# RMS norms summed by token quarters, a spread by selecting matmuls, and a new order around the norms, in a two-block transformer kernel

### What is the reference?

```python
def _rmsnorm(x, g):                       # also on the 768 and 256 latents of the MLA
    inv = lax.rsqrt(jnp.mean(xf * xf, axis=-1, keepdims=True) + EPS)
    return (xf * inv) * g
# first block
h = _rmsnorm(x, g_mix) * (1 + sc1) + sh1
x = x + gt1 * _hybrid_mixer(h, ...)       # dilated attention and MLA (norms of c_q and c_kv inside)
h = _rmsnorm(x, g_ffn) * (1 + sc2) + sh2
x = x + gt2 * ((silu(h @ w_gate) * (h @ w_up)) @ w_down)
x = _rmsnorm(x, g_final)
# second block, layers 0 and 1
hx = modulate(x, norm1_g[i], sh1, sc1)    # RMS norm, gain, scale and shift
hc = modulate(ctx, norm1_g[i], csh1, csc1)
px_all = hx @ w_in[i]; kvc = hc @ w_in[i][:, K_OFF:]
qx, kx, kc = rms_norm(each head of 128, q_norm_g or k_norm_g)
... attention, Fourier and pool mixers ... ; x_new = x + g1 * ox
x_new = x_new + g2 * expert_choice_ffn(modulate(x_new, norm2_g[i], sh2, sc2), 16 experts)
if not last: the same for ctx
```

### What does the change do?

- Norm sums: a chunk's tokens are cut in four quarters, and four matmuls with 32 columns of ones put each quarter's sums in a column group of its own (32 partitions) of one bank, a quarter as wide. ScalarE takes the root (mean and epsilon by its scale and bias) straight from the bank, and VectorE the reciprocal, both a quarter as wide. Four matmuls with one column of the identity, repeated 128 times, as weights then spread each quarter's values over all 128 partitions into another bank, from which VectorE scales the chunks.
- The last norm of the first block and the first of the second share sums: ScalarE squares x and x times the gain, both are summed after the down projection, and the second norm's root is computed from the two sums. Its output is scaled from x directly; the last norm of the first block is applied to x afterwards.
- The context's first norm is moved: in layer 0 into the FFN of the first block, in layer 1 between tiles of the input projection.
- The down projection ends bank by bank: its last two weight tiles (four steps) are taken for one bank after another.
- The norms of q and k heads put sums of several units into three banks; their spreads stand before the last tile of the input projection.
- Expert loop of layer 1: the gather stands between the gate and the up product.

```diff
+            def root(stage, n, cnt):                      # ScalarE
+                act.wait_ge(*me.full(stage))
+                b = me.bank(stage)
+                act.activation(rs(n), b[:, 0:n // 4], ACT.Sqrt, bias=eps[:, 0:1], scale=1.0 / (cnt * P)).then_inc(
+                    me.freed(stage), 1)
...
+            for c in range(DC):                           # ScalarE, after the down projection
+                act.wait_ge(*me.read("down", c))
+                act.activation(h1(c), x1(c), ACT.Square).then_inc(S["sq_ready"], 1)
+                g = PCOL["g_final"] + c
+                act.activation(SQG[:, c, :], x1(c), ACT.Square, scale=pcol[:, g:g + 1]).then_inc(S["sq_ready"], 1)
+            act.wait_ge(*me.next("sum_ready"))
+            act.activation(inv[:, 0:2 * P], inv[:, 0:2 * P], ACT.Sqrt, scale=1.0 / D).then_inc(S["inv_ready"], 1)
+            shift(DC, lambda c: mod2[:, 0, 0, 0, c:c + 1], h1, "h_ready")
...
-            def mean_square(bankname, n, width, iv):      # VectorE
-                v.tensor_scalar(iv, b[:, 0:n], 1.0 / width, EPS, ALU.mult, ALU.add).then_inc(me.freed(bankname), 1)
-            def inverse(bankname, iv):
-                v.reciprocal(iv, iv).then_inc(S["ms_ready"], 1)
+            def inverse(stage, n):
+                dve.wait_ge(*me.read(stage))
+                v.reciprocal(rs(n), rs(n)).then_inc(S["ms_ready"], 1)
+            def scale(bankname, n, cnt, src, a, dst, sig):
+                dve.wait_ge(*me.full(bankname))
+                b = me.bank(bankname)
                 for c in range(cnt):
-                    v.scalar_tensor_tensor(dst(c), src(c), a(c), iv, ALU.mult, ALU.mult).then_inc(me.signs(sig), 1)
+                    v.scalar_tensor_tensor(dst(c), src(c), a(c), b[:, 0:n], ALU.mult, ALU.mult).then_inc(me.signs(sig), 1)
...
+            scale((0, "n1xb"), T, DC, x1, lambda c: ac2[:, 0, 0, 0, c:c + 1], h1, "scaled")
+            scale("nfb", T, DC, x1, lambda c: pcol[:, PCOL["g_final"] + c:PCOL["g_final"] + c + 1], x1, "x_ready")
...
                         for s in sets:                    # VectorE, expert loop of layer 1
                             w = SET[s]["w"]
+                            take_gather(e)
                             dve.wait_ge(*me.read((i, e, "G", s)))
                             dve.wait_ge(*me.full((i, e, "U", s)))
...
-                        take_gather(e)
...
-            def norm(stage, n, cnt, sq):                  # TensorE
-                    last = mm(b[:, 0:n], ones[:, 0:P], sq(c), c == 0, c == cnt - 1)
+            def sums(stage, n, cnt, sq):
+                for c in range(cnt):
+                    pe.wait_ge(*me.next("sq_ready"))
+                    last = by_quarters(me.bank(stage)[:, 0:n // 4], sq(c), c == 0, c == cnt - 1)
+            def by_quarters(o, sq, start, stop):
+                w = sq.shape[-1] // 4
+                for j in range(4):
+                    last = mm(o[32 * j:32 * j + 32, :], ones[:, 0:32], sq[:, w * j:w * j + w], start, stop)
+                return last
+            def spread(stage, i, n, part):
+                b = me.bank(stage, i)
+                w = n // 4
+                for j in range(4):
+                    last = mm(b[:, w * j:w * j + w], ident[:, 32 * j:32 * j + 1].to_broadcast([P, P]), part[:, 0:w], True, True)
+            def norm(stage, n, cnt, sq, to):
+                sums(stage, n, cnt, sq)
+                pe.wait_ge(*me.next("ms_ready"))
+                spread(to, 0, n, rs(n))
...
-            norm("nq", T, 6, lambda c: SQ6[:, c, :])
+            sums("nq", T, 6, lambda c: SQ6[:, c, :])
             dense((("kr", 0), 0), w, 0, ROPE, h1, o=lambda b: b[NOPE:QK, :])
-            norm("nkv", T, 2, lambda c: SQ6[:, c, :])
+            pe.wait_ge(*me.next("ms_ready"))
+            spread("nqb", 0, T, rs(T))
+            sums("nkv", T, 2, lambda c: SQ6[:, c, :])
             mm(b[NOPE:QK, :], perm[NOPE:QK, NOPE:QK], KRT[NOPE:QK, 0, :], True, True).then_inc(me.fills("krr"), 1)
+            pe.wait_ge(*me.next("ms_ready"))
+            spread("nkvb", 0, T, rs(T))
...
+                if t == 6:                                # in the FFN
+                    sums((0, "n1c"), C, DC, hc)
+                if t == 7:
+                    pe.wait_ge(*me.next("ms_ready"))
+                    spread((0, "n1cb"), 0, C, rs(C))
...
+            ends = [tile("down", 2, D, t), tile("down", 2, D, t + 1)]
+            for c in range(DC):
+                for k in range(4):
+                    last = mm(banks[c][:, :], ends[k // 2][:, k % 2, c * P:(c + 1) * P], ACTF[:, 2 * t + k, :],
+                              False, k == 3)
+                last.then_inc(me.fills("down", c), 1)
+            for c in range(DC):
+                for k, sq in enumerate((h1(c), SQG[:, c, :])):
+                    pe.wait_ge(*me.next("sq_ready"))
+                    last = by_quarters(me.bank("nf", k)[:, 0:P], sq, c == 0, c == DC - 1)
+            pe.wait_ge(*me.next("ms_ready"))
+            spread((0, "n1xb"), 0, T, inv[:, 0:P])
...
-                            mm(b[:, 0:n], ones[:, 0:P], SQB[:, ch, a0:a0 + n], True, True).then_inc(
-                                me.fills((i, "qkn"), k), 1)
+                            last = by_quarters(me.bank((i, "qkn"), k)[:, c0:c0 + w], SQB[:, ch, a0:a0 + n], True, True)
...
+                pe.wait_ge(*me.next("ms_ready", 3))
+                for u, (ch, a0, n) in enumerate(qk_units(i)):
+                    k, c0, w = stat_at(u, i)
+                    spread((i, "qknb"), u, n, RSB[k][:, c0:c0 + w])
                 w = tile((i, "in", 5), DC, 256)
...
                         expert_product(e, 0, "G", xs, lambda s: [((i, 1 - e, "XT", s), 0, e == 0)])
+                        gather(e)
                         expert_product(e, 1, "U", xs, lambda s: ())
-                        gather(e)
                         turn(e, "XT", "XG")
                         turn(e, "T", "U")
```

More of the change, by code:

```diff
@@ L161, in plan @@
     r.add(("kr", 0)); b.add(("kr", 0)); side("kr", 0)
+    b.add("nqb")
     b.add("nkv")
     b.add("krr")
+    b.add("nkvb")
     for t in range(4):
@@ L181, in plan @@
         b.add(("ffn", t), 4)
-    r.add("down", FC // 2); b.add("down", DC)
-    b.add("nf")
+        if t == 6:
+            b.add((0, "n1c"))
+        if t == 7:
+            b.add((0, "n1cb"))
+    r.add("down", FC // 2)
+    b.add("down", DC)
+    b.add("nf", 2)
     for i in range(LAYERS):
         sets = SETS[i]
-        b.add((i, "n1x")); b.add((i, "n1c"))
+        if i:
+            b.add((i, "n1x"))
+        b.add((i, "n1xb"))
         for t in IN_ORDER:
             if t == 1:
-                b.add((i, "qkn"), len(qk_units(i)))
+                b.add((i, "qkn"), 3)
+            if t == 5:
+                b.add((i, "qknb"), len(qk_units(i)))
+            if i == 0 and t == 3:
+                b.add("nfb")
+            if i and t == 3:
+                b.add((i, "n1c"))
+            if i and t == 4:
+                b.add((i, "n1cb"))
             r.add((i, "in", t))
@@ L205, in plan @@
             b.add((i, "n2" + s))
+        for s in sets:
+            b.add((i, "n2" + s + "b"))
         na = AC if i == 0 else TC
@@ L243, in plan @@
             r.add((i, e, "w"), 12)
-            for m in ("G", "U"):
-                for s in sets:
-                    b.add((i, e, m, s))
+            b.add((i, e, "G", "x"))
             gather(e)
+            b.add((i, e, "U", "x"))
             turn(e)
@@ L261, in plan, with stat_at, stat_widths @@
     return b, r
+def stat_at(u, i):
+    ch, a0, n = qk_units(i)[u]
+    if a0 == 0:
+        return ch // 4, ch % 4 * P, P
+    return 2, [v for v in qk_units(i) if v[1]].index((ch, a0, n)) * (C // 4), C // 4
+def stat_widths(i):
+    return [4 * P, (HQ + HKV - 4) * P, sum(1 for v in qk_units(i) if v[1]) * (C // 4)]
 def qk_units(i):
@@ L530, in build @@
         PD = wv(13824 + 2 * (ZX + ZC), 2, A)
-        SQB, INVB = wv(9216, 6, A), wv(13824, 6, A)
+        SQB = wv(9216, 6, A)
+        RSB = [W[:, 13824 + 512 * k:13824 + 512 * (k + 1)] for k in range(3)]
+        SQG = wv(13312, DC, T)
         SQX = wv(9216, DC, A)
@@ L769, in norm, with squares, shift @@
             def norm(*streams):
[L772 to L778, removed]
-                    if b is not None:
-                        for c in range(cnt):
-                            act.wait_ge(*me.next("scaled"))
-                            act.activation(dst(c), dst(c), ACT.Identity, bias=b(c)).then_inc(S["h_ready"], 1)
+                for n, cnt, src, sq, stage, b, dst, stands in streams:
+                    squares(cnt, src, sq, stands)
+                for n, cnt, src, sq, stage, b, dst, stands in streams:
+                    root(stage, n, cnt)
+                for n, cnt, src, sq, stage, b, dst, stands in streams:
+                    if b is not None:
+                        shift(cnt, b, dst, "h_ready")
+            def squares(cnt, src, sq, stands):
```

(122 more changed lines are left out.)

110 lines of the change are left out of this document (62 added, 48 removed).

### What did one profiled run look like?

How to read it: one execution, slowest core, us unless ns; L and a number is a source line. 1 busy time by engine, 2 the same in 40 slices (tenths; PEclk the granted TensorE clock), 3 DMA queues, 4 the chain that set the end, 5 groups by cost and what they waited for, 6 DMA issues and landing times.

```text
span 2935.1 us, 28899 instructions
## 1 busy us (share of the span) xinstructions
PE 2743.3 (93%) x11796; PEld 1264.3 (43%) x11796; DVE 959.1 (33%) x1691; ACT 466.0 (16%) x970; POOL 107.4 (4%) x109
## 2 busy tenths in 40 slices
PE   7999889999999998999978999999899979999999
PEld 3543354444444444555543444444445533333333
DVE  6435531048774004276151000000127442222222
ACT  2131130001000003115131111111222321111111
POOL 1000000000000000000001111111000000000000
PEclk9899999999999999999998999999999989999999
DMA  8503403054566320111037999999712037999996
GB/s 315 185 18 117 139 1 110 17 186 172 217 240 230 129 86 29 36 48 39 29 122 278 400 399 394 397 399 401 248 43 72 15 129 303 411 415 400 412 414 247
DMA packets 155847, 604.67 MB, mean 206 GB/s; under 512 B 12080, under 2 KB 80304, under 8 KB 97344
## 3 DMA queue, kind: packets, MB, share of 16 engines
q1 hardware_dynamic: 144624, 574.52, 50.2%
q0 software_dynamic: 9696, 25.33, 3.1%
q10 hardware_dynamic: 1456, 3.86, 0.4%
HBM read 592.12 MB, written 14.70 MB: 207 GB/s over the span
## 4 chain that ended last, share of the span: by engine, by line
PE 71%; issue 14%; DMA 7%; DVE 6%; ACT 2%; POOL 0%; SPq 0%; POOLq 0%; DVEq 0%; ACTq 0%
PE ps L1589 69%; DMA expert_sums_x<-W 5%; ACT W L794 1%; DVE stat L1180 1%; DVE inv L1065 1%; PE ps L2113 1%; DVE W L1542 0%; ACT W L807 0%; DVE W L1345 0%; DMA ring<-in_w_in 0%; PE ps L1697 0%; PE ps L1595 0%; PE ps L2070 0%; DVE stat L1178 0%; DMA h_rows_c<-W 0%
## 5 line engine op out<-in xcount | busy, mean ns | idle before, releaser
L1589 PE MATMUL ps<-HT,ring 128*128 128x512 f32 (+1 forms) x2128 | 860.3, 566 | 24.7 <-ACT HT L782 21.1
L1589 PE MATMUL ps<-W 128*64 128x512 f32 (+7 forms) x3000 | 612.5, 506 | 35.7 <-ACT W L807 20.3
L1589 PEld LDWEIGHTS ps<-HT,ring 128*128 128x128 f32 x2128 | 406.2, 191 | 474.7 <-issue 461.3
L1589 PE MATMUL ps<-ring,W 128*64 128x512 f32 (+3 forms) x3168 | 469.0, 492 | 4.9 <-issue 2.6
L1589 PEld LDWEIGHTS ps<-W 128*64 128x64 f32 (+4 forms) x3000 | 242.9, 139 | 358.4 <-issue 322.2
L1589 PE MATMUL ps<-W,ring 128*128 128x512 f32 (+2 forms) x736 | 322.2, 596 | 10.4 <-DMA ring<-in_w_in 5.4
L1589 PEld LDWEIGHTS ps<-ring,W 128*64 128x64 f32 (+2 forms) x3168 | 171.4, 126 | 284.4 <-issue 255.4
L1021 DVE CUSTOM_DVE_ANT_0 prods<-ring,cond,pcol 128x1024 f32<-128x1024 f32 x208 | 267.0, 1283 | 29.5 <-DMA ring<-in_ada_w 13.8
L1589 PEld LDWEIGHTS ps<-W,ring 128*128 128x128 f32 (+2 forms) x736 | 136.0, 185 | 193.5 <-issue 190.4
L1299 DVE SCALAR_TENSOR_TENSOR XC<-ps,mod,XC 128x512 f32<-128x512 f32 (+1 forms) x128 | 90.6, 716 | 356.8 <-PE ps L1589 323.2
L1472 DVE TENSOR_TENSOR W<-ps,W 128x512 f32<-128x512 f32 (+1 forms) x32 | 17.9, 558 | 521.1 <-PE ps L1589 521.1
(11 more groups left out here) (203 smaller groups left out, 1477.8 us busy)
## 6 DMA issues: line engine op xcount, KB each, us to landing
ring<-in_w_gate SPq DMA_DIRECT2D x139, 1024.0 KB, 9.7
ring<-in_w_up SPq DMA_DIRECT2D x75, 1024.0 KB, 9.3
W<-in_w_up SPq DMA_DIRECT2D x64, 1024.0 KB
W<-in_w_down SPq DMA_DIRECT2D x64, 1024.0 KB, 7.4
HT<-in_w_down SPq DMA_DIRECT2D x64, 1024.0 KB, 10.2
ring<-in_ada_w SPq DMA_DIRECT2D x48, 1024.0 KB, 8.0
ring<-in_w_in SPq DMA_DIRECT2D x30, 1024.0 KB, 7.6
ring<-in_w_ada_rest SPq DMA_DIRECT2D x16, 1024.0 KB, 6.7
```

The lines of the kernel that those rows point to most:

```text
L1589: ins = nc.tensor.matmul(o, l, r, start=start, stop=stop)
```

### How long did it take before?

| | |
|---|---|
| median of 3 runs | 2927.23 us (2927.1 to 2928.31) |
| profiled execution | 2936.95 us, span 2935.1 us |
| TensorE matmul busy | 2743.3 us (93%) |
| TensorE weight load busy (overlaps) | 1264.3 us (43%) |
| VectorE busy | 959.1 us (33%) |
| ScalarE busy | 466.0 us (16%) |
| GpSimd busy | 107.4 us (4%) |
| mean granted TensorE clock | 0.972 of full |
| DMA | 604.67 MB, 206 GB/s in the mean; 405 GB/s and a share of 0.98 from 2455 to 2900 us (expert loop of layer 1) |

### What was expected?

TensorE, 93% busy, was taken to set the end, by adding squares itself or waiting for the norm's small steps; gains less the costs of spreads came to about 51 us, so 2876 us, between 2859 and 2895.

### Faster or slower?

Change in run time: -1.5%.

| | before | after |
|---|---|---|
| median | 2927.77 us | 2883.52 us |
| ratio (95% interval) | | 0.9853 (0.9838 to 0.9867) |
| span of the profiled execution | 2935.1 us | 2881.4 us |
| mean granted TensorE clock | 0.972 | 0.980 |

The change makes the kernel 44.3 us, 1.5%, faster. The two profiles differ by 53.7 us, mostly since the profiled execution of before was one of those (2937 us against 2927) in which the clock was low for a stretch that the change doesn't touch, so the table of stages further down takes another kernel as its reference.

What follows compares the result with a forecast made beforehand.

Steps and rivals of the forecast that it cites:

- first norm, up to the first attention: The kernel's first norm: its cheaper sums and small steps were to give 5 us.
- latent norms and MLA, up to the third wait for a weight tile: The latent norms were to cost 1 us, since the second spread waits behind six scalings.
- norm before the FFN: This norm loses about 4 us of sums and 2.5 of small steps, to be won back; one of three, together 19.
- FFN, down, two norms, context norm: Pause after down falls from 30 us to about 11, with some 3.5 us put into FFN and projection: 15.5 us gained.
- head norms, layer 0: Norms of q and k heads in layer 0, where TensorE waited: 4 us won.
- norms before the experts, layer 0: Layer 0's norm before the experts was to give 4 us.
- experts of layer 0, norm at layer 1's input: The norm at layer 1's input loses about 4 us of sums and 2.5 of small steps, to be won back.
- head norms, layer 1: Norms of q and k heads in layer 1: 3.5 us lost to spreads.
- norm before the experts, layer 1: Layer 1's norm before its experts loses about 4 us of sums and 2.5 of small steps, to be won back.
- gather ahead of the up product: Layer 1's expert loop: VectorE's copy is hidden, a wait on the product's multiplication remains; 0.55 us times 16 experts, 8.5 gained.
- 30 us to about 11: Between the down matmuls and the first normed chunk, shared sums and the moved context norm shorten TensorE's 30 us to about 11.
- The context's sums and the spread for the first block's last norm: Work that the sharing and the moved context norm put into FFN and projection, some 3.5 us.

### Why was the prediction right, and where its steps missed?

**The main cause, and it was named rightly.** The prediction said that TensorE's own sums and its pauses for the norm's small steps set the time, and that both shrink: 2876 us, against 2883.5 measured. A chunk of 512 tokens costs TensorE 0.22 us instead of 0.86, as four column groups run side by side (eight records of 128 columns that use the whole width, those of a spread, take 0.89 us from their start to the next matmul, at full clock), and all sums 30.5 us instead of 90.8. The run that took each sum four times over, and so gave TensorE's time back with all else kept, measured 2953.6 us, 70 us more, with 17 us of gaps of another kind in it. With the later norms' reciprocals 1.9 us longer, of the 2.4 that each had become shorter, it was 2900.4 us, 17 us more. So the cheap sums are the main cause, and the narrower reciprocal comes second; together they are worth more than the 44.3 us measured, since the spreads take some of it back. The Trainium skill's page "TensorEngine Tiling (Array Packing)", section "Theoretical Speedup", gives up to four times where a small dimension is at most 32 (here the 32 columns of ones); this trace agrees, with 0.22 us against 0.86.

**The nearness of the total is partly luck.** Stage by stage (the table below) five stages fell short of their price by 19.9 us together, and 12.0 us came back in four others, 3.4 of them in a stretch that was put at nothing.

**What pays it back.** The spreads are new TensorE work of about 37 us, and they carry a wait of their own. A balance of the two profiles: sums 60.3 us less, spreads 37.2 more, waits for norms 35.2 us instead of 50.4, waits in the last expert loop 6.8 instead of 13.6; together 45.1 us less, of the 53.7 by which the profiles differ. It leaves out the waits for weight tiles (6.7 us more) and the clock (7.9 us less in the first attention, 3.4 in layer 0's); some 4 us stay unaccounted for.

By stages, with the kernel that had only the gather moved as the reference (from its trace and the changed kernel's; in the last stage the loop in the trace of the kernel before and in the changed one's, 492.48 and 487.19 us):

| stretch | predicted, us gained | measured |
|---|---|---|
| first norm, up to the first attention | 5 | -2.0 |
| latent norms and MLA, up to the third wait for a weight tile | -1 | -2.9 |
| norm before the FFN | 6.5 | 0.8 |
| FFN, down, two norms, context norm | 15.5 | 19.4 |
| head norms, layer 0 | 4 | 1.9 |
| layer 0 attention (not changed) | 0 | 3.4 |
| norms before the experts, layer 0 | 4 | 6.8 |
| experts of layer 0, norm at layer 1's input | 6.5 | 8.4 |
| head norms, layer 1 | -3.5 | -3.5 |
| norm before the experts, layer 1 | 6.5 | 6.3 |
| gather ahead of the up product | 8.5 | 5.3 |

The measured column adds up to 43.9 us, the predicted one to 52; the prediction took 19 for three times 6.5.

**First norm, "gives 5": wrong, it lost 2.** The first normed chunk was ready 4.3 us sooner (21.1 us against 25.4). But the projection behind it needs weight tiles that land when the DMA queues get to them: the first made TensorE wait 3.5 us, and the second landed near 42 us, with the first norm early or late. The first attention then began at 116.1 us in the changed kernel, and at 113.4 and 114.1 us in two kernels whose first norm was later; in all five traces with the early norm it began at 114.6 us or after. The prediction credited the norm's own time and had not asked when the second tile lands. From the second tile to the first attention the changed kernel took 74.2 us and the reference 71.3; in the 10 us behind the tile the granted clock was 0.71 in the one and 1.00 in the other, which is the likeliest reason for the loss (argued from the traces, not tried apart).

**Norm before the FFN, 6.5: mis-sized.** In the changed kernel the root is done at 650.6 us, but VectorE first works through four products for the conditioning vectors, queued ahead:

```profile
648.18 1.27 DVE L1099 CUSTOM_DVE_ANT_0 prods<-ring,cond,pcol 128x1024 f32<-128x1024 f32 x1
...
652.16 1.28 DVE L1099 CUSTOM_DVE_ANT_0 prods<-ring,cond,pcol 128x1024 f32<-128x1024 f32 x1
...
653.49 0.95 DVE L1143 RECIPROCAL inv<-inv 128x128 f32<-128x128 f32 x1
654.50 2.08 PE L1683 MATMUL ps<-inv,ident 128*128 128x128 f32 x8 [5.09 <-DVE inv L1143]
```

TensorE stands 5.09 us, of which 2.9 are for them (650.6 to 653.5). Before the change the same products hid behind 7 us of sums. From the end of the output projection to the FFN the pause went from 13.64 to 10.85 us, a gain of 2.8; 2.0 us of that were lost ahead of it, 1.6 in the output projection, at a granted clock of 0.83 in 10 us, so that the stage gained 0.8.

**The pause between down and input projection, "30 us to about 11": 9.3.** The mechanism held. Undoing the sharing alone brought the pause to 17.4 us, so sharing gives 8.1 us of the 20.7; undoing the bank-by-bank end alone gave 10.6 us, so that part is worth 1.25; what is left, 11.3 us, goes to the narrower norm, the context's norm moved away and what overlaps. Some of what the old pause cost was clock: in the reference the second norm's eight chunks of sums, right behind the wait, took 10.0 us at a granted clock of 0.71, and the first norm's 7.03 at 1.00. The context's sums and the spread for the first block's last norm, put at 3.5 us together, cost less: FFN and down lost 1.2 us, and the spread takes 1.05 in the projection.

**The gather: right mechanism, wrong size.** 0.55 us for each of 16 experts was taken as the copy's wait of 0.8 us less a short rest; the rest was 0.37 us, since only four transposes (0.66 us) stand between the up product's end and the need for VectorE's multiplication. With the gather moved alone the kernel before was 5 us faster, and its last expert loop 6.3 us shorter in the trace; in the changed kernel the loop is 5.3 us shorter.

**Head norms and the two latent norms** came out as priced in sign: in layer 1, where TensorE had not waited, eight units' cheap sums (1.74 us instead of 6.18) don't pay for their spreads (7.25 us), and 3.5 us are lost. The second latent norm's spread waits 3.70 us behind six scalings, as foreseen.

**The norms before layer 0's experts and at layer 1's input** gave more than priced, 6.8 us against 4 and 8.4 against 6.5; this was not taken apart.

**Layer 0's attention, 3.4 us,** was not touched and not predicted; its clock differed (0.69 in 10 us of the reference, 1.00 after). It took 107.0 us in both traces with the old norms and 103.6 to 105.2 us in all six with the new ones, so it need not be chance; why the clock fell there stays open.

### What carries over to other kernels?

When a sum over partitions is made with a matrix of ones, all 128 rows of the result are the same number: split the columns over the column groups, and do root and reciprocal on a quarter of the width; but count the spread behind it, about 1 us for 512 columns and 2 us at the lower clock, and leave out units that TensorE had not waited for. Before crediting an earlier step with its time, look for the next thing that its consumer needs (a weight tile, a queue of other work on the engine of the next step): the two largest misses here were of that kind. And before comparing two profiles, compare the granted clock in stretches that the change leaves alone.

### What did the runs show of the hardware that was not expected?

- The same first attention took 21.84 us at a granted clock of 0.56 in one execution and 13.97 us at 1.00 in others, of the kernel with only the gather moved and of the changed one. Ahead of it TensorE had been busy at full clock and had stood 0.8 us in each. At 0.56 it ran mostly at the lower of its two levels, 1.2 GHz. The Trainium skill's page "TensorE: Matmul & The Clock Gate", Part 1, calls the point at which the clock rises at a kernel's start "run-variable"; these traces show such a difference in the middle of a kernel, and here it is worth 7.9 us.
- A spread of eight records took 1.16 us at a granted clock of 1.00, even after a wait of 3.81 us (in the run with the longer reciprocals), and 2.08 us at 0.50, after a wait of 5.09 us. The length of the wait alone doesn't tell which: with two norms in a row it took 1.16 us at 1.00 after 2.24 us, and 2.07 at 0.50 after 1.47. The first norm's is an exception, with 2.07 us at a recorded 1.00.

```profile
1125.35 1.16 PE L1690 MATMUL ps<-inv,ident 128*128 128x128 f32 x8 [3.81 <-DVE inv L1418]
```

- With four times as many short matmuls for the sums TensorE stood 31.0 instead of 13.7 us without a visible releaser, up to 4.5 us at a time. What it waited for stays open.
